# A mixture-of-experts decoder step: the token gather with its short third tile, in one piece

### What is the reference?

```python
D_MODEL, N_GROUPS, EXPERTS_PER_GROUP, D_EXPERT, TOP_K = 1024, 4, 4, 512, 2

def _moe(h, w_gr, b_gr, w_er, b_er, w_g, w_u, w_d):
    ...                                   # top-1 group, top-2 experts in it -> comb (tokens x 4 x 4)
    out = jnp.zeros_like(hf)
    for g in range(N_GROUPS):
        a = jnp.einsum('md,edf->mef', hf, w_g[g])
        u = jnp.einsum('md,edf->mef', hf, w_u[g])
        hid = jax.nn.silu(a) * u * comb[:, g, :, None]
        out = out + jnp.einsum('mef,efd->md', hid, w_d[g])
    return out.reshape(B, T, D)
```

### What does the change do?

The multiplies of the gather take only the rows of a tile that hold tokens (128, 128, 32), so the clearing of `h2t` and ScalarE's wait for it are left out; and the two halves of the gather of the next block are issued together, behind the up products.

```diff
-        def gather(i, n, halves=(0, 1)):
+        def gather(i, n):
 
             pe.wait_ge(n["dispatch"], i + 1)
-            for g in halves:
+            for g in range(2):
                 for k in range(4):
-                    for m in range(3):
+                    for m, (o, w) in enumerate(TILES):
                         last = mm(pm[g][:, PAIR * k:PAIR * k + PAIR],
-                                  h2t[:, m, 512 * g + 128 * k:512 * g + 128 * k + 128],
-                                  Dg[:, m].rearrange("p a b -> p (a b)"), m == 0, m == 2)
+                                  h2t[0:w, m, 512 * g + 128 * k:512 * g + 128 * k + 128],
+                                  Dg[0:w, m].rearrange("p a b -> p (a b)"), m == 0, m == 2)
                 last.then_inc(n["gathered"], 1)
...
             if more:
-                gather(i + 1, n, (0,))
+                gather(i + 1, n)
             pe.wait_ge(n["hidden"], i + 1)
             for f in range(4):
                 last = tr(pm[5][:, PAIR * f:PAIR * f + PAIR], hid[0:PAIR, 128 * f:128 * f + 128], PAIR)
             last.then_inc(n["turned"], 1)
-            if more:
-                gather(i + 1, n, (1,))
...
-            act.wait_ge(*when("h2t padding"))
             token_major(2)
...
-            G.memset(h2t[:, 2, :], 0.0).then_inc(mark("cleared", "h2t padding"), 1)
```

### What did one profiled run look like?

One profiled execution on the slowest core, in us unless ns is written; L12 is line 12 of the kernel. 1 busy time (PEld: TensorE's weight loads), 2 busy tenths in 40 slices (PEclk: granted clock), 3 DMA queues, 4 the chain that ended last, 5 costly groups with the idle time before them and its releaser, 6 DMA issues.

```text
span 923.0 us, 12487 instructions
## 1 busy us (share of the span) xinstructions
PE 846.8 (92%) x4791; PEld 580.0 (63%) x4791; DVE 399.7 (43%) x992; ACT 258.4 (28%) x626; POOL 36.1 (4%) x85
## 2 busy tenths in 40 slices
PE   4889999988899799999999986876999999999995
PEld 3457777766666689888898872655545445553533
DVE  3120003665678865556546538434223232323225
ACT  3121102675545233353332531012110110111012
POOL 1000000000310000000000100310000000000000
PEclk9959999999999799999999995895999999999997
DMA  7955765544357711143111732899499999999811
GB/s 196 348 171 182 240 217 182 182 140 135 92 171 240 228 47 47 47 131 92 52 47 46 197 92 64 248 333 395 168 395 384 395 397 394 390 397 363 305 60 53
DMA packets 134412, 190.65 MB, mean 207 GB/s; under 512 B 6656, under 2 KB 90283, under 8 KB 134309
## 3 DMA queue, kind: packets, MB, share of 16 engines
q1 hardware_dynamic: 134360, 189.94, 60.7%
HBM read 178.98 MB, written 10.95 MB: 206 GB/s over the span
## 4 chain that ended last, share of the span: by engine, by line
PE 81%; DVE 10%; ACT 4%; issue 2%; SPq 2%; DMA 1%; DVEq 0%; POOL 0%; ACTq 0%; POOLq 0%
PE bank L431 78%; PE bank L434 3%; DVE arena L1695 2%; DMA arena<-in_w_ada 1%; DVE arena L1273 1%; DVE arena L1136 1%; ACT arena L1947 1%; SPq L2369 1%; ACT arena L1940 0%; DVE arena L1258 0%; ACT arena L1938 0%; ACT arena L1951 0%; DVE arena L1573 0%; DVE arena L1468 0%; ACT arena L2044 0%
## 5 line engine op out<-in xcount | busy, mean ns | idle before, releaser
L431 PE MATMUL bank<-arena 128*128 128x288 f32 (+8 forms) x4494 | 805.2, 409 | 53.4 <-DVE arena L1160 8.6
L431 PEld LDWEIGHTS bank<-arena 128*128 128x128 f32 (+4 forms) x4494 | 543.5, 173 | 300.2 <-issue 168.7
L434 PE MATMUL bank<-arena 128*128 128x128 f32 (+6 forms) x297 | 51.9, 311 | 18.5 <-DMA arena<-in_w_conv 7.2
L434 PEld LDWEIGHTS bank<-arena 128*128 128x128 f32 (+6 forms) x297 | 37.8, 158 | 38.0 <-issue 19.4
L2044 ACT ACTIVATE arena<-arena 128x288 f32<-128x288 f32 (+1 forms) x56 | 25.1, 448 | 121.9 <-DVE arena L1258 121.9
L1856 DVE TENSOR_TENSOR arena<-arena,bank 128x288 f32<-128x288 f32 x64 | 28.8, 455 | 29.3 <-PE bank L431 27.9
L1273 DVE SCALAR_TENSOR_TENSOR arena<-arena 128x312 f32<-128x312 f32 x72 | 39.4, 547 | 2.5
L1127 DVE TENSOR_TENSOR arena<-bank,arena 128x18 f32<-128x18 f32 x24 | 4.2, 174 | 78.4 <-PE bank L431 78.4
L1836 DVE SCALAR_TENSOR_TENSOR arena<-bank,arena 128x512 f32<-128x512 f32 x8 | 5.5, 692 | 71.4 <-ACT arena L2242 71.4
L1942 ACT ACTIVATE arena<-arena 128x288 f32<-128x288 f32 (+4 forms) x60 | 33.5, 558 | 2.0
L2077 ACT ACTIVATE arena<-bank 128x288 f32<-128x288 f32 x40 | 16.2, 405 | 53.9 <-PE bank L431 30.2
(11 more groups left out here) (239 smaller groups left out, 444.6 us busy)
## 6 DMA issues: line engine op xcount, KB each, us to landing
arena<-in_w_in SPq DMA_DIRECT2D x36, 1024.0 KB, 6.6
arena<-in_w_exp_gate SPq DMA_DIRECT2D x8, 4096.0 KB, 16.1
arena<-in_w_exp_up SPq DMA_DIRECT2D x8, 4096.0 KB, 19.4
arena<-in_w_exp_down SPq DMA_DIRECT2D x8, 4096.0 KB, 16.8
arena<-in_w_ada SPq DMA_DIRECT2D x24, 1024.0 KB, 5.5
arena<-in_state_gla SPq DMA_DIRECT2D x4, 1024.0 KB, 6.6
out_gla_s<-arena SPq DMA_DIRECT2D x4, 1024.0 KB, 9.0
arena<-in_w_out SPq DMA_DIRECT2D x4, 1024.0 KB, 6.0
```

Of the source, the lines that this page charges most:

```text
L431: return T.matmul(out, lhsT, rhs, start=start, stop=stop)
L434: return T.transpose(out, in_, ident[0:n, 0:n])
```

### How fast was the old version?

| what | number |
|---|---|
| profiled execution: time, span | 924.82 us, 923.0 us |
| TensorE multiplies, busy | 846.8 us (92%) |
| TensorE weight loads, busy | 580.0 us (63%) |
| VectorE / ScalarE / GpSimd busy | 399.7 / 258.4 / 36.1 us |
| chain that ended last, share of TensorE | 81% |
| 700 to 850 us: TensorE busy, granted clock | 150.0 of 150 us, 1.00 |
| 11.0 to 17.6 us and 17.7 to 21.2 us: granted clock | 1.00 and 1.00 |

### Faster or slower?

Change in run time: +4.4%.

The changed kernel took 962.98 us (median of 4 runs, 961.65 to 964.56), against 923.07 us of the kernel before beside it: ratio 1.0435, 95% interval 1.0398 to 1.0471. It is 40 us slower.

What follows compares the result with a forecast made beforehand. The prediction took TensorE, busy without a gap at a granted clock of 1.00, to set the pace; 924.8 + 6.2 (merge) + 30 (changes of shape) = 961 us, range 940 to 969 us.

Steps and rivals of the forecast that it cites:

- The saving of a short tile: In the gather's third tile: multiplies of 32 rows stream the same 128 columns, so nothing saved.
- The merge of the two halves: In seven expert blocks: TensorE waits uncovered for VectorE's copy of transposed hidden values, 0.88 us each, 6.2 us more.
- the other wait: TensorE's wait ahead of the hidden values' transposes: already hidden by the gather's first half, so the merge gains nothing.
- The term of the changes of shape: In all 8 gathers: alternating 128 and 32 rows costs 0.53 us per group, 34 us, taken as 30 us.
- The reading at the head: Transposes of 128, 128, 32 rows at the kernel's start: 0.86 us a group, 0.53 us of it for two shape changes.
- Its base of 0.11 us a load: Head of the kernel: loads keeping to few rows, 33 in 3.59 us, taken as the price without shape changes.
- The 30 us: Shape changes in all 8 gathers: 34 us, lowered because transposes inside the expert block suggested somewhat less.
- The first gather was counted like the others: Gather ahead of the first block: priced as one of 8 equal gathers, 8 groups each, at clock 1.00.
- What was worth nothing: The dropped memset (0.95 us, over long before ScalarE's wait) and the overflow blocks, which don't run: both worth nothing.

### Why was the prediction right, and where its terms were not?

**The main cause: changing between 128 and 32 rows.** The kernel became 40 us slower, and 37.4 us of it show between the two profiles. Read from the traces, the changes of shape cost about 21.6 us in the seven later gathers, the first gather, where they also hold the clock low, 9.1 us, and the copy that the merge lays bare 6.7 us. A gather is the 24 multiplies that fetch the tokens of one block; with the short tile, every third of them has 32 rows and the others 128. With the short tile alone, the halves of the gather left apart, the kernel took 951.16 us against 923.57 before, and with the same multiplies ordered so that half of the changes of shape go, the changed kernel fell from 962.98 to 945.87 us. At the full clock a gather takes 5.35 us with all rows, 6.89 with four stays in the 32-row shape and 8.44 with eight: 0.386 us for each stay, which is one change there and one back. Where it goes is seen best in the first gather, at the lower clock. Weight loads there in the changed kernel (start us, us, count, idle ahead):

```profile
645.14 0.50 PEld L431 LDWEIGHTS bank<-arena 32*128 32x128 f32 x2 [0.23 <-issue]
645.86 0.93 PEld L431 LDWEIGHTS bank<-arena 128*128 128x128 f32 x4 [0.22 <-issue]
647.01 0.50 PEld L431 LDWEIGHTS bank<-arena 32*128 32x128 f32 x2 [0.23 <-issue]
647.73 0.93 PEld L431 LDWEIGHTS bank<-arena 128*128 128x128 f32 x4 [0.23 <-issue]
```

In the kernel before, the table products and the whole first gather show as one group of loads with no idle time shown inside it:

```profile
642.45 8.04 PEld L431 LDWEIGHTS bank<-arena 32*128 32x128 f32 x56 [1.53 <-DVE arena L1873]
```

The six loads of one piece now stand in two groups with 0.22 to 0.23 us of idle ahead of each: the next load, which otherwise runs beside the multiply before it, waits at each change of shape. At this clock of 0.50 the six take 1.87 us (645.14 to 647.01). With the merge alone, all rows kept, loads ran at 0.21 us each at 0.50 (29 in 6.10 us, 642.50 to 648.60), so a stay costs about 0.6 us there. The Trainium skill, "TensorEngine Tiling (Array Packing)", section Tiling Modes, says that changing the tiling mode, not just the tile, drains the engine. These gaps agree.

**The saving of a short tile is nothing.** Said ahead, and right: the 32-row multiplies stream the same 128 columns, and the three gathers of 5.35, 6.89 and 8.44 us leave no room for a gain from fewer rows. The Trainium skill, "TensorEngine Tiling (Array Packing)", section Overview, lists up to four times the speed where a small dimension is at most 32. No run here shows it; every short multiply of these gathers used the same 32 rows of the engine.

**The merge of the two halves.** Said: the copy of the transposed hidden values, 0.88 us, loses its cover in seven blocks, 6.2 us, and nothing is gained at the other wait. Right in kind and size: with the merge alone, all rows kept, the trace shows 0.87 us bare and 0.96 us more a block, 6.7 us over seven; the time was 927.54 against 923.57 us, 4.8 us by the ratio (2.3 to 7.2).

**The term of the changes of shape was mis-sized.** The prediction put 0.53 us on the two changes of a piece, from transposes of 128, 128 and 32 rows at the head of the kernel, and took 30 us for all gathers. At the full clock it is 0.386 us: 7 gathers x 8 x 0.386 = 21.6 us. The reading at the head does not carry the price. Its base of 0.11 us a load comes from transposes of which nearly all stream only 24 or 9 columns, and the head was taken to run at the full clock. The multiplies of the 128-row transposes there take as long as at 0.50. In the kernel before, at 11.0 to 17.6 us, at 626.2 to 627.8 us (0.50) and at 731.0 to 731.5 us (1.00; count, busy us, mean ns of one, idle before):

```profile
L434 PE MATMUL bank<-arena 128*128 128x128 f32 x16 | 5.5, 447 | 3.3 <-DMA arena<-in_x_sample 3.3
L434 PE MATMUL bank<-arena 128*128 128x128 f32 x7 | 1.8, 429 | 0.0
L434 PE MATMUL bank<-arena 128*128 128x128 f32 x4 | 0.6, 271 | 0.0
```

The 1.00 that the profile gives for the head says little: it gives 1.00 for the first 5 us too, in which TensorE runs nothing, and the trace's record of the clock begins at 35.3 us. At 0.50 128-row transposes follow each other at 0.21 us (626.58 to 627.86). With that the group at the head leaves about 0.33 us for the two changes, an estimate from these rows (0.86 - 2 x 0.21 - 0.11). The same pattern inside the block, at 1.00, takes 0.54 us (720.71 to 721.25) and leaves 0.21. The 30 us stands between these readings without a working of its own. Why the changes cost the transposes less than the gather, whose multiplies are two instructions each, is left open.

**The first gather was counted like the others, and that step missed.** It was priced within the same sum, an eighth of 30 us, 3.8 us. It costs 9.1 us with the gate products behind it (24.0 against 14.9 us): besides its changes of shape, the granted clock, 0.50 when it starts, rose to 1.00 inside the full-row gather and stayed at 0.50 through the short one. With that gather alone put back to 128 rows the stretch fell to 15.3 us. So the forecast of 961 us stands near the measured 962.98 partly by luck, as two errors cancel: 30 x 7/8 = 26.3 us against 21.6 for the seven later gathers, 4.7 us too much, and 3.8 us against 9.1 for the first, 5.3 us too little.

**What was worth nothing.** The clearing of the 96 spare rows by GpSimd, which went, had been over at 615.2 us, long before ScalarE's copies of that tile at 634.0, and nothing that can be seen came of leaving it out; no overflow block ran; no wait of TensorE for weights appears after either.

### What carries over to other kernels?

In this kernel a short last tile saved nothing on TensorE, as the streamed columns stayed the same, and it cost 27 us by standing between full tiles. Count the changes of shape before cutting rows; padding with zeros was the faster form here, and short pieces put side by side paid half as many changes. When one piece of work covers the wait of another, moving it needs a look at both waits, the one it goes to and the one it leaves. What is dear at full clock can be dearer at a stage's start, where the engine comes in at the lower clock: the same short gather took 8.44 us in the blocks and 15.0 us at their start. A price read at one place of a trace holds for another only if the clock and the work there are the same.

### What was not expected of the hardware?

The granted clock depended on the shape of the work in the first gather. TensorE was marked busy throughout in each kernel, yet in the changed kernel the clock stayed at 0.50 from the first multiply of the short-tile gather (643.99 us) to 2 us past its last (661.1), and with full rows it rose 2.8 us after the first multiply (643.40 to 646.2); with the merge alone, also full rows, 6.2 us after. With half the changes of shape it still stayed at 0.50 to the end of the gather. In the later blocks the same short gathers ran at 1.00 and did not lower it. Why the clock rose in the one and not in the other is not shown.
